# Decoder layer on one core: the sample's score chain moved ahead of and between the prompt's attention units, the row stores on another queue, the first weights in another order

### What is the reference?

```python
q, k, v, qm, gb, gc, h = _project(hp, w_in[l])
o_att = _moba_attention(q, k, v, 0, slopes)                  # prompt: 8 heads
mk, mv = jnp.split(mem_prompt @ w_mem_kv[l], 2, axis=-1)
o_mem = _mem_attention(qm, mk, mv)                           # prompt: 4 memory heads
cz, c_state = _short_conv(gc * h, zeros, w_conv[l])
hp = _finish(hp, o_att, gb * cz, o_mem, *ffn)
...
q, k, v, qm, gb, gc, h = _project(hs, w_in[l])               # samples
k_all = _pad_to_blocks([cache_k[l, page_table].reshape(rows), k])
v_all = _pad_to_blocks([cache_v[l, page_table].reshape(rows), v])
o_att = _moba_attention(q, k_all, v_all, past_len, slopes)
...
# _finish: rms norms, @ w_out, layer norm, router, top-4 experts, layer norm
# the rows k, v, mk, mv of the prompt and k, v of the samples are outputs too
```

### Which lines change?

Four things are changed; the arithmetic stays.

1. SyncE loads the conv weights, the memory's input and weights, and only then the query weights; the tiles are made in the order CC, mkv, CQ, qs, CK. Sample 0's keys are scored after the first CK tile instead of after the last mkv tile. GpSimd asks for the keys of sample 1 before it makes `head_slope_eye`.
2. The stores of the rows are issued by SyncE (behind `w_out`) instead of ScalarE. `probs_t` moves from `work` (where `k_rows` lies) to `gate_up_w`, so the units no longer wait for `rows_stored`; VectorE waits for it before `mask_values(0)`.
3. The last keys are scored before the first unit, and the rest of the sample's chain follows between units 0 to 8; it was spread from unit 2 on, and its second half lay behind the units.
4. The page values of samples 0 and 1 are multiplied between units (steps 6 and 9). The steps behind the units are shifted accordingly, `out_proj(0)` by two samples.

```diff
-        probs_t = work[:, 0:2 * AW].rearrange("p (i n) -> p i n", i=2)
+        probs_t = gate_up_w[:, 0, 2 * AW:4 * AW].rearrange("p (i n) -> p i n", i=2)
...
-        tiles = ([("small", i) for i in range(3)] + [("proj", CQ + j) for j in range(4)] +
-                 [("proj", CC + j) for j in range(4)] + [("qs", 0)] +
-                 [("mkv", j) for j in range(4)] + [("proj", CK + j) for j in range(8)] +
+        tiles = ([("small", i) for i in range(3)] + [("proj", CC + j) for j in range(4)] +
+                 [("mkv", j) for j in range(4)] + [("proj", CQ + j) for j in range(4)] + [("qs", 0)] + [("proj", CK + j) for j in range(8)] +
...
-        SCORED_AFTER = {("mkv", 3): 0, ("proj", CK + 1): 1, ...
+        SCORED_AFTER = {("proj", CK): 0, ("proj", CK + 1): 1, ...
...
 @block.sync
-            sp.dma_start(w_in_a[:, :, 0:512], w_in_k[:, :, 0:512]).then_inc(w_q_in, 16)
             sp.dma_start(w_in_b, w_in_k[:, :, 2048:2560]).then_inc(w_ch_in, 16)
             sp.dma_start(mem_x.rearrange("p k t -> p (k t)"), mem_prompt).then_inc(w_mem_in, 16)
             sp.dma_start(w_mem, w_mem_kv[0].rearrange("(k p) n -> p k n", p=PARTS)).then_inc(w_mem_in, 16)
+            sp.dma_start(w_in_a[:, :, 0:512], w_in_k[:, :, 0:512]).then_inc(w_q_in, 16)
...
             sp.dma_start(w_o, w_out[0].rearrange("(j p) n -> p j n", p=PARTS)).then_inc(w_out_in, 16)
+            sp.wait_ge(tile_copied, len(tiles))
+            sp.dma_start(rows_of(k_prompt[0, 0]), k_rows).then_inc(rows_stored, 16)
+            ... five more stores, taken from ScalarE
...
 @block.tensor
             pe.wait_ge(tile_copied, len(tiles))
+            spread_own()
+            score_keys(NS - 1)
             unit_scores(0)
             for i in range(NU + 2):
                 if i + 1 < NU:
                     unit_scores(i + 1)
-                if i == LAST_KEYS_AT:
-                    spread_own()
-                    score_keys(NS - 1)
-                if i == LAST_KEYS_AT + 2:
-                    sum_gates()
-                if i == LAST_KEYS_AT + 3:
-                    spread_penalty()
-                if i == LAST_KEYS_AT + 5:
-                    turn_exps()
+                if i == 0:
+                    sum_gates()
+                elif i == 1:
+                    spread_penalty()
+                elif i == 2:
+                    turn_exps()
+                elif i == 4:
+                    turn_parts()
+                elif i == 6:
+                    page_values(0)
+                elif i == 7:
+                    turn_factors()
+                elif i == 9:
+                    page_values(1)
                 if 1 <= i <= NU:
                     turn_probs(i - 1)
                 if 2 <= i:
                     unit_values(i - 2)
...
-            for b in range(NS):
+            pe.wait_ge(conv_kept, 1)
+            square_sums()
+            for b in range(2, NS):
+                page_values(b)
...
 @block.scalar
-                    if n == 0:
-                        act.wait_ge(rows_stored, 16 * 6)
...
 @block.gpsimd
             load_keys(0)
+            load_keys(1)
...
-            for b in range(1, NS):
+            for b in range(2, NS):
                 load_keys(b)
...
 @block.vector
+            keep_own()
+            gate_sums(1)
+            add_places(1)
             for i in range(NU + 1):
                 unit_visit(i)
... choose_blocks at 0, penalize at 1, spread_own_exp at 3, part_weights at 5, scale_rows at 8
+            dve.wait_ge(o_copied, NU)
+            dve.wait_ge(rows_stored, 16 * 6)
+            mask_values(0)
+            mask_values(1)
```

More of the change, by code:

```diff
@@ L388, in layer_kernel @@
         tile_no = {t: i for i, t in enumerate(tiles)}
-        SCORED_AFTER = {("mkv", 3): 0, ("proj", CK + 1): 1, ("proj", CK + 3): 2, ("proj", CV + 1): 3, ("proj", CV + 3): 4,
+        SCORED_AFTER = {("proj", CK): 0, ("proj", CK + 1): 1, ("proj", CK + 3): 2, ("proj", CV + 1): 3, ("proj", CV + 3): 4,
                         ("proj", CM + 1): 5, ("proj", CB + 1): 6}
@@ L432, in masked_count @@
             return b + 1 + b // 4
-        LAST_KEYS_AT = 2
         def columns_of(pe, quad):
@@ L484, in _ @@
             sp.dma_start(w_o, w_out[0].rearrange("(j p) n -> p j n", p=PARTS)).then_inc(w_out_in, 16)
+            sp.wait_ge(tile_copied, len(tiles))
+            rows_of = lambda t: t.rearrange("(c p) h d -> p c (h d)", p=PARTS)
+            sp.dma_start(rows_of(k_prompt[0, 0]), k_rows).then_inc(rows_stored, 16)
+            sp.dma_start(rows_of(v_prompt[0, 0]), v_rows).then_inc(rows_stored, 16)
+            sp.dma_start(rows_of(mem_k_prompt[0, 0]), mkv_rows[:, :, 0:MW]).then_inc(rows_stored, 16)
+            sp.dma_start(rows_of(mem_v_prompt[0, 0]), mkv_rows[:, :, MW:2 * MW]).then_inc(rows_stored, 16)
+            sp.dma_start(k_sample[0, :, 0].rearrange("b h d -> b (h d)"), k_new).then_inc(rows_stored, 16)
+            sp.dma_start(v_sample[0, :, 0].rearrange("b h d -> b (h d)"), v_new).then_inc(rows_stored, 16)
             sp.wait_ge(keys_scored, NS)
@@ L720, in turn_factors, with page_values @@
                   .then_inc(small_made, 1)
+            def page_values(b):
+                out = bank[6 + b % 2]
+                cols = slice(32 * (b // 4), 32 * (b // 4) + 32)
+                if b >= 2:
+                    pe.wait_ge(om_ready, masked_count(b - 2))
+                for g in range(PAGES):
+                    if g % (PAGES // 2) == 0:
+                        if g:
+                            last.then_inc(unit_read, 1)
+                        pe.wait_ge(ring_in[ring_of(b)][g // (PAGES // 2)], ring_total(b, g // (PAGES // 2)))
+                    grp = g % 4
+                    last = pe.matmul(out[32 * grp:32 * grp + 32, :], scores[:, g, cols],
+                                     ring[ring_of(b)][:, g * AW:(g + 1) * AW], start=(g < 4), stop=False)
+                last.then_inc(unit_read, 1)
+                if b == 0:
+                    pe.wait_ge(po_copied, 1)
+                for grp in range(4):
+                    part = slice(grp * PARTS, (grp + 1) * PARTS)
+                    last = pe.matmul(out[32 * grp:32 * grp + 32, part], po_new[:, b // 4, 32 * grp:32 * grp + 32], v_new[:, part],
+                                     start=False, stop=True)
+                last.then_inc(pv_done, 1)
             pe.wait_ge(tile_copied, len(tiles))
+            spread_own()
+            score_keys(NS - 1)
             unit_scores(0)
@@ L757, in _ @@
             memory_queries(0)
-            turn_parts()
             memory_queries(1)
@@ L840, in memory_columns @@
                                          mem_masked[:, q, j * PARTS:(j + 1) * PARTS], grp_sel, start=True, stop=True)
-            pe.wait_ge(ptt_copied, 2)
-            for b in range(NS):
[L844 to L866, removed]
@@ L867, in _ @@
+            pe.wait_ge(conv_kept, 1)
+            square_sums()
+            for b in range(2, NS):
+                page_values(b)
+                if b == 2:
                     memory_queries(2)
-                elif b == 1:
                     memory_queries(3)
+                elif b == 3:
                     pe.wait_ge(mix_ready, 1)
-                    pe.wait_ge(rows_scaled, 1)
                     pe.wait_ge(w_out_in, 16)
                     out_proj(0, bank[2:4], [0])
-                elif b == 2:
@@ L875, in _ @@
                     turn_memory_scores()
+                elif b == 4:
                     out_proj(0, bank[2:4], [1])
-                elif b == 3:
                     turn_memory_probs()
+                elif b == 5:
+                    memory_values()
                     out_proj(1, bank[0:2], [0])
-                elif b == 4:
-                    memory_values()
-                elif b == 5:
+                elif b == 6:
                     memory_columns()
@@ L1169, in _ @@
             act.wait_ge(tile_copied, len(tiles))
[L1170 to L1176, removed]
             def sample_exps():
@@ L1185, in sample_exps, with keep_own_probs, scale_parts @@
                 act.activation(own_exp, own_exp, ACT.Exp).then_inc(sm_exp, 1)
+            def keep_own_probs():
+                act.wait_ge(small_made, OWN_PROBS_MADE)
+                act.activation(po_new, bank[5][0:NS, 0:2 * PARTS].rearrange("p (u r) -> p u r", u=2), ACT.Copy)\
+                   .then_inc(po_copied, 1)
+            def scale_parts():
+                act.wait_ge(parts_shifted, 1)
+                act.activation(part_scales, part_scales, ACT.Exp).then_inc(parts_scaled, 1)
             def keep_turned_exps():
@@ L1195, in _ @@
             for i in range(NU + 2):
-                if i == LAST_KEYS_AT + 5:
+                if i == 2:
                     sample_exps()
-                if i == LAST_KEYS_AT + 6:
+                elif i == 3:
                     keep_turned_exps()
+                elif i == 5:
+                    keep_own_probs()
+                elif i == 6:
+                    scale_parts()
```

(31 more changed lines are left out.)

### Where does the old version spend its time?

The page is one execution under the profiler, slowest core; times in us unless marked ns, Lnnn a source line. Parts: engine busy times, 40 slices in busy tenths (PEclk is TensorE's granted clock), DMA queues, the critical chain, the costliest instruction groups (busy, mean ns, idle before and its releaser), DMA issues.

```text
span 1367.7 us, 20843 instructions
## 1 busy us (share of the span) xinstructions
PE 1043.5 (76%) x7486; PEld 397.4 (29%) x7487; DVE 424.0 (31%) x920; ACT 219.3 (16%) x484; POOL 129.5 (9%) x164
## 2 busy tenths in 40 slices
PE   6969738896799699965655459975968995868956
PEld 5736425333323133312111112221222331122313
DVE  2000123543844243432123112331324351233414
ACT  0100236122211012110100001111101110111102
POOL 4246340110520000000000000000000000000000
PEclk9989878996799799988878768987989997889978
DMA  9499953997699993699999999799999989999992
GB/s 336 152 385 387 406 230 105 367 423 302 262 405 420 422 420 145 267 424 422 422 422 422 422 422 422 320 424 421 422 422 422 410 333 422 422 422 422 422 422 116
DMA packets 85111, 500.32 MB, mean 366 GB/s; under 512 B 9181, under 2 KB 9882, under 8 KB 33530
## 3 DMA queue, kind: packets, MB, share of 16 engines
q1 hardware_dynamic: 76864, 449.90, 80.3%
q0 software_dynamic: 6864, 48.39, 9.0%
q10 hardware_dynamic: 1354, 1.65, 0.3%
HBM read 497.20 MB, written 2.71 MB: 366 GB/s over the span
## 4 chain that ended last, share of the span: by engine, by line
DMA 45%; PE 40%; SPq 6%; issue 3%; DVE 3%; POOL 2%; ACT 1%; ACTq 0%; DVEq 0%; POOLq 0%
DMA gate_up_w<-in_w_gate_up 27%; PE bank L984 13%; DMA down_w<-in_w_down 11%; PE bank L1033 10%; PE bank L608 3%; DMA ring_a<-in_cache_v,page_row 3%; DMA out<-gate_up_w 2%; SPq L463 2%; PE bank L1045 2%; SPq L538 1%; DMA ring_a<-in_cache_k 1%; PE bank L766 1%; PE bank L854 1%; SPq L462 1%; PE bank L956 1%
## 5 line engine op out<-in xcount | busy, mean ns | idle before, releaser
L984 PE MATMUL bank<-gate_up_w,ring_b 128*32 128x512 f32 x3264 | 446.5, 654 | 209.2 <-DMA gate_up_w<-in_w_gate_up 209.1
L984 PEld LDWEIGHTS bank<-gate_up_w,ring_b 128*32 128x32 f32 x3264 | 88.9, 113 | 453.1 <-DMA gate_up_w<-in_w_gate_up 304.8
L1928 DVE TENSOR_TENSOR ring_b<-bank,work 32x512 f32<-32x512 f32 x100 | 68.4, 684 | 486.4 <-ACT work L1337 484.8
L1033 PE MATMUL bank<-down_w,ring_b 128*32 128x512 f32 x1632 | 191.8, 602 | 17.8 <-DMA down_w<-in_w_down 17.8
L1337 ACT ACTIVATE work<-bank 32x512 f32<-32x512 f32 x100 | 58.9, 589 | 245.9 <-PE bank L1033 244.7
L1033 PEld LDWEIGHTS bank<-down_w,ring_b 128*32 128x32 f32 x1632 | 51.6, 112 | 154.6 <-issue 116.1
L1529 POOL TENSOR_TENSOR gate_up_w<-gate_up_w,ring_a 128x1024 f32<-128x1024 f32 x1 | 2.5, 2524 | 973.0 <-ACT gate_up_w L1383 973.0
L1331 ACT ACTIVATE ring_b<-bank 128x256 f32<-128x256 f32 x51 | 19.6, 384 | 347.5 <-PE bank L1010 347.5
L1953 DVE TENSOR_SCALAR ring_b<-bank 128x256 f32<-128x256 f32 x51 | 21.7, 425 | 153.6 <-PE bank L984 153.6
L608 PE MATMUL bank<-x_cols,gate_up_w 128*128 128x264 f32 x256 | 61.2, 400 | 4.5 <-DMA gate_up_w<-in_w_in 4.5
L608 PEld LDWEIGHTS bank<-x_cols,gate_up_w 128*128 128x128 f32 x256 | 49.7, 196 | 18.2 <-issue 5.1
(11 more groups left out here) (381 smaller groups left out, 971.5 us busy)
## 6 DMA issues: line engine op xcount, KB each, us to landing
gate_up_w<-in_w_gate_up SPq DMA_DIRECT2D x256, 1024.0 KB, 14.6
down_w<-in_w_down SPq DMA_DIRECT2D x128, 1024.0 KB, 11.9
ring_b<-in_cache_k SPq DMA_DIRECT2D x36, 256.0 KB, 7.7
ring_a<-in_cache_k SPq DMA_DIRECT2D x36, 256.0 KB, 6.2
gate_up_w<-in_w_in SPq DMA_DIRECT2D x4, 2048.0 KB, 14.4
gate_up_w<-in_w_out SPq DMA_DIRECT2D x1, 4096.0 KB, 35.7
ring_a<-in_w_in SPq DMA_DIRECT2D x1, 2048.0 KB, 22.8
ring_a<-in_w_mem_kv SPq DMA_DIRECT2D x1, 2048.0 KB, 21.7
```

The costliest lines, as they stand in the source:

```text
L984: last = pe.matmul(p_gu[side][g * SLOTS:(g + 1) * SLOTS, :], xg_t[:, k % 4, k // 4, side * SLOTS:(side + 1) * SLOTS], gate_up_w[:, k, :].r ...
L1033: last = pe.matmul(p_down[at_row:at_row + SLOTS, :], hid_t[:, r, k, :], down_rows[:, k, r, h * HALF:(h + 1) * HALF], start=(k == 0), stop= ...
L1928: dve.tensor_tensor(quad_rows[block * SLOTS:(block + 1) * SLOTS, h * HALF:(h + 1) * HALF], bank[1][h * PAIR:h * PAIR + SLOTS, :], down_par ...
```

### How long did it take before?

| | |
|---|---|
| median of three runs (lowest to highest) | 1371.62 us (1368.14 to 1374.36) |
| the profiled execution: its time, its span | 1369.52 us, 1367.7 us |
| TensorE busy | 1043.5 us (76%) |
| VectorE, ScalarE, GpSimd busy | 424.0, 219.3, 129.5 us |
| DMA | 500.32 MB, mean 366 GB/s |
| chain that ended last, by engine | DMA 45%, PE 40%, queue of SyncE 6% |

### Did it help?

Run time went down by 2.4%.

The kernel after takes 1339.24 us (median of four runs, 1337.17 to 1342.35), the kernel before 1372.99 us in the same comparison: ratio 0.9756 with a 95% interval of 0.9715 to 0.9797, about 33.7 us less. The profiled execution of after took 1342.35 us; its span is 1340.6 us, against 1367.7 us before.

A forecast was written before the change was run, and what follows sets the result against it. The prediction took the kernel as bound in turn by a 34.15 us store wait and by DMA standing still while the units run; 1371.6 - 30 (stores) - 7 (front) gave about 1335 us, range 1318 to 1352.

The forecast's parts named there:

- The main cause: Units' start: a store's wait of 34.15 us held the buffer the units turn through; without it they start some 30 us earlier.
- The term for the stores: While the units run: with the store's wait removed, idle DMA falls from 36 to about 6 us, a gain of 30 us.
- 5 us for the last keys: Ahead of unit 0: the last keys, formerly scored in the store's shadow, cost some 5 us, inside formerly idle time.
- The step on the DMA hole: 191 to 227 us: DMA idles for lack of a free ring half, paid back in waits of 14.78 and 23.29 us.
- the way to a slower kernel: Early units: chain makes TensorE wait, units end no earlier, page values add, stores delay masking; about 1379 us, slower 0.04.
- early loads: Between the units: page values 0 and 1 let loads of samples 2 and 3 start near 185 us instead of 235.
- The term for the front: Kernel's front: conv and memory tiles first free the ring half about 15 us sooner, of which 7 us counted.
- The experts kept their length: Behind the units: router and experts keep their length and start earlier by the time gained.

### Why was the prediction right on the time, and where its steps failed?

**The main cause was named rightly.** The units' second step turned probabilities into the buffer that the key rows were being stored from, and so waited for the stores. Another buffer takes that wait away. With only that and the stores' queue changed, the kernel took 1347.3 us against 1375.1 us, 27.8 us less, out of some 34 us for the whole change. With the buffer alone, the stores left on ScalarE's queue, it took 1349.0 us against 1372.9 us. So the removed wait is the cause; what the queue may add or take is too small for these runs to tell (ratios 0.9802 and 0.9814, each known to about half a per cent).

The Trainium skill's page "DMA: Bandwidth & Descriptors", section "Issuing engines are not separate DMA queues", says that DMAs of the scalar, sync or gpsimd engine end up on the same 16 DMA engines and interleave. By that rule moving the stores should change little but the issuing, and the two times agree.

**The term for the stores was too large: 30 us predicted, 22.4 to 22.7 us measured.** The store's wait is 34 us long in the chain of waits, and I took nearly all of it; counted as idle DMA the 30 us were a fall from 36 to 6 us, and it fell to 14 us with the wait removed, to 11 us in the whole change. But TensorE worked for the first part of it, on unit scores and on the last sample's keys, until 169 us; its own wait behind the store was 22.1 us long, and from 169 to 187 us it ran no instruction at all. The first unit value moved from 191.6 to 169.2 us, 22.4 us, and 22.7 us arrive at the samples' output projection (324.5 to 301.8 us). I had named only 5 us for the last keys, too little for all that had run in the wait's shadow.

**The step on the DMA hole failed, though its size was near.** The prediction said that 36 us of idle DMA while the units ran were paid back later, in waits of 14.8 and 23.3 us for values, and that page values between the units would give this back. What shrank the hole was the removed wait: with it alone, and no page values among the units, the hole went from about 36 to 14 us, 22 us less, beside 22.7 us gained at the samples' output projection. With the sample's chain and two samples' page values moved among the units, and nothing else, DMA over 140 to 260 us was 0.71 busy against 0.69 before; with the wait removed it was 0.89 busy, with or without them. Nor did the waits behind the units shrink with the hole. With the wait removed alone the stretch from the end of the units to the samples' output projection took 97 us, exactly as before, with TensorE busy for 84 of the 97 us. The same with the wait removed and the front changed (weights, tiles and first keys in another order): 97 us again, and both waits, 15.0 and 23.6 us, still in the chain. TensorE stood still for values for 8.4 us in all there. The chain of waits is followed back from one load to the matmul that released its buffer, and it leaves out that TensorE does other work meanwhile. This stretch is filled mostly by TensorE's own work; as DMA was 0.92 to 0.93 busy in it too, a shorter TensorE part alone might not shorten it by as much, which no run here tests.

**The sample's chain and the page values among the units gave nothing that can be seen where the samples' output projection starts.** Alone they left that start at 324.2 us (324.5 before); added to the stores' part they left it at 302.1 us (301.8 without them); the whole change has it at 297.4 us, and the change without them at 296.3 us. They move some 8.5 us of work from behind the units to between them. As TensorE executes it either way, the units end later by what the rest gets shorter: 235.7 instead of 227.2 us with the chain alone. The prediction had seen this as the way to a slower kernel, at 1379 us; it came out as neither gain nor loss.

The gain was to come from early loads, and here a step of the prediction failed: the loads of samples 2 and 3 were to start near 185 us. Sample 2's did (185.8 us). Sample 3's started at 224.1 us in the whole change, later even than in the kernel without the chain (215.5 us). GpSimd, which asks for them, runs its program in order, and its load of the router's weights, which stands ahead of them, waited 34.0 us for the samples' memory scores, made behind the units; the ring half had been free since 199 us. TensorE then stood still for sample 3's values for 7.9 us. Whether the page values among the units would pay with the router's load placed behind sample 3's was not run.

The medians lean the chain's way all three times: 1365.4 against 1375.1 us alone (ratio 0.9939, 0.9904 to 0.9974), 1343.8 against 1347.3 us with the stores' part, 1339.2 against 1342.4 us in the whole change; in the last two the intervals overlap. In the first the profiled executions, at the same mean granted clock of 0.874, are 2.5 us apart, and the rest goes with the clock of the runs (median 0.868 before, 0.874 with the chain). Whether the chain raises the clock stays open.

**The term for the front: 7 us predicted, about 5 us measured, and only beside the stores' part.** Freeing the ring half earlier fills the idle DMA from 40 to 80 us (0.52 to 0.76 busy), but DMA then moves less from 80 to 120 us (346 against 387 GB/s), TensorE stands still for 10.5 us for one sample's keys, and a lead of 12 us at the keys of sample 2 is down to 4 us at those of sample 3. The tiles end 4 us earlier. Beside the stores' part that is worth 4.7 us at the start of the samples' output projection (302.1 to 297.4 us), or 5.5 us without the chain (301.8 to 296.3 us). Alone no gain can be told from none: 1369.3 us, ratio 0.9975 (0.9942 to 1.0008), and the samples' output projection starts at 324.4 us (324.5 before). There the stores land 4.7 us earlier, and in the profiled execution the units lose all of it, with the granted clock at 0.50 for 13 us.

**The sum.** 22.7 us for the wait and 4.7 us for the front are 27.4 us, and the two profiled executions are 27.1 us apart, at the samples' output projection as at the end. The experts kept their length, as predicted. The prediction had 37 us and 1335 us; between the medians it is about 34 us, with 1339.2 us for the kernel after. Of these 34 us the traces account for 27; the rest lies in the executions, since the profiled one of before was 3.5 us under its median and that of after 3.1 us above its own. Measured by the traces, the sum was 10 us too large, 7 us of it in the term for the stores and 2 us in that for the front. That the forecast of 1335 us still lies only 4 us from the median is in part luck: the executions added 6.6 of the 10 us that the two terms had too much.

### What carries over to other kernels?

The length of a wait in the chain is no measure of what its removal gives; look at the waits of the engine that sets the pace, which had work under the first part of it (34 us in the chain, 22 us in TensorE's own waits, 22 to 23 us gained). Idle DMA and waits for loads in the chain are worth something only if TensorE stands still for them: compare its busy time in that stretch, and its own waits by line (8.4 us here against 38.6 us in the chain). When several changes are made together, run the smallest alone too: one buffer moved gave 23.9 us of some 34, and a rewrite of the order of the work added none that the traces show. When work is moved forward so that loads can start early, look at the program of the engine that asks for them: here another wait stood ahead of the load (34.0 us), and the load came no earlier.

### What did the runs show of the hardware that was not expected?

In one profiled execution a lead of 4 to 5 us was lost while TensorE's clock was at its lower level. The kernel with only the front changed (weights, tiles and first keys in another order) came out of the store's wait, in the last part of which TensorE ran almost nothing (1.1 us of the 18 us up to 187 us), and was granted 0.50 from 187 to 200 us, busy for all 13 us with 37 matmuls; the kernel before was granted 0.74 in the same stretch and was busy for 9.4 us with 40. From 214 to 228 us the two showed 1.00 and 0.88. The Trainium skill's page "TensorE: Matmul & The Clock Gate", in "Part 1: The HAM clock gate", says that the clock has a half-rate state at 1.2 GHz for an idle array and a full one at 2.4 GHz. The trace agrees as to the levels: matmuls of 128x512 in float32 took 592 ns where the granted clock was 1.00, and 1061 ns where it was 0.50. Each kernel was profiled once, and why the low level lasted longer in one than in the other isn't shown by these runs.
